# Weight requests, the last two down tiles, the sample's copy and six output tiles placed anew in a four-layer trunk

**Profiler page.** How to read it: one execution, slowest core, us unless ns; L and a number is a source line. 1 busy time by engine, 2 the same in 40 slices (tenths; PEclk the granted TensorE clock), 3 DMA queues, 4 the chain that set the end, 5 groups by cost and what they waited for, 6 DMA issues and landing times.

```text
span 2687.0 us, 44779 instructions; the slowest of 8 cores (2664.8 to 2687.0 us)
## 1 busy us (share of the span) xinstructions
PE 2628.8 (98%) x14372; PEld 1404.4 (52%) x14544; DVE 1858.2 (69%) x1991; ACT 1327.0 (49%) x2239; POOL 1215.8 (45%) x1773
## 2 busy tenths in 40 slices
PE   7999889999999999999999999999999999999998
PEld 4554334665555444566465544456546554445653
DVE  6988654775588875577468887457747888746764
ACT  6775432553466543355256754245426665424542
POOL 6874332442567443344266644234426754424431
PEclk9999999999999999999999999999999999999999
DMA  9879966844835886774483688486456476938432
GB/s 215 167 152 144 147 120 147 159 68 111 165 95 135 166 166 123 151 130 72 114 180 95 136 166 167 108 178 97 71 139 142 118 169 137 171 91 173 72 71 88
DMA packets 221365, 356.97 MB, mean 133 GB/s; under 512 B 141584, under 2 KB 142736, under 8 KB 221136
## 3 DMA queue, kind: packets, MB, share of 16 engines
q0 software_dynamic: 45504, 164.12, 37.2%
q1 hardware_dynamic: 175488, 189.71, 28.5%
q10 hardware_dynamic: 144, 0.26, 0.0%
HBM read 415.79 MB, written 69.84 MB: 181 GB/s over the span
## 4 chain that ended last, share of the span: by engine, by line
PE 88%; SPq 4%; DVE 3%; DMA 2%; issue 2%; POOL 1%; ACT 1%; DVEq 0%; POOLq 0%; ACTq 0%
PE psum_all L708 24%; PE psum_all L652 22%; PE psum_all L687 18%; PE psum_all L578 14%; PE psum_all L624 7%; SPq L1542 2%; DMA sb_sm<-sb_hs 2%; SPq L1523 1%; PE psum_all L648 1%; PE psum_all L591 0%; PE psum_all L599 0%; PE psum_all L601 0%; DVE sb_hs L1011 0%; DVE sb_r L1112 0%; DVE sb_r L1080 0%
## 5 line engine op out<-in xcount | busy, mean ns | idle before, releaser
L1404 POOL TENSOR_TENSOR sb_r<-sb_r 128x1024 bf16<-128x1024 f32 (+1 forms) x176 | 426.7, 2424 | 699.6 <-DVE sb_r L1156 389.7
L708 PE MATMUL psum_all<-sb_h,sb_w 128*128 128x366 bf16 x4224 | 656.5, 317 | 0.0
L687 PE MATMUL psum_all<-sb_h,sb_w 128*128 128x512 bf16 x2760 | 615.5, 381 | 19.6 <-DVE sb_r L1145 9.5
L652 PE MATMUL psum_all<-sb_w,sb_r 128*128 128x512 bf16 x2713 | 595.8, 379 | 3.5 <-issue 0.6
L708 PEld LDWEIGHTS psum_all<-sb_h,sb_w 128*128 128x128 bf16 x4224 | 408.6, 97 | 247.8
L578 PE MATMUL psum_all<-sb_h,sb_w 128*128 128x364 bf16 (+3 forms) x3072 | 489.8, 313 | 5.8 <-DVE sb_r L1102 2.9
L687 PEld LDWEIGHTS psum_all<-sb_h,sb_w 128*128 128x128 bf16 x2816 | 275.7, 98 | 353.3 <-issue 27.5
L652 PEld LDWEIGHTS psum_all<-sb_w,sb_r 128*128 128x128 bf16 x2772 | 270.9, 98 | 327.2 <-issue 1.6
L578 PEld LDWEIGHTS psum_all<-sb_h,sb_w 128*128 128x128 bf16 x3072 | 298.9, 98 | 174.3 <-issue 11.9
L1152 DVE SCALAR_TENSOR_TENSOR sb_r<-psum_all,sb_vec,sb_r 128x1092 f32<-128x1092 f32 (+2 forms) x224 | 244.4, 1109 | 147.4 <-ACT sb_r L917 147.3
L900 ACT ACTIVATE sb_r<-psum_all,sb_vec 128x1024 f32<-128x1024 f32 x176 | 195.5, 1112 | 256.6 <-PE psum_all L687 251.7
(11 more groups left out here) (96 smaller groups left out, 2258.9 us busy)
## 6 DMA issues: line engine op xcount, KB each, us to landing
sb_w<-wts POOLq DMA_DIRECT2D x312, 512.0 KB, 9.1
res<-sb_x SPq DMA_DIRECT2D x112, 512.0 KB, 3.7
sb_x<-res SPq DMA_DIRECT2D x112, 512.0 KB, 5.4
sb_x<-xp SPq DMA_DIRECT2D x32, 512.0 KB, 9.3
sb_g<-gains SPq DMA_DIRECT2D x16, 512.0 KB, 8.3
yp<-sb_x SPq DMA_DIRECT2D x15, 512.0 KB, 2.9
sb_h<-sb_hs SPq DMA_TRANSPOSE x120, 3.4
res<-sb_x SPq DMA_DIRECT2D x7, 256.0 KB, 4.9
```

The lines of the kernel that those rows point to most:

```text
L652: m = pe.i.matmul(bank(2 * k + hf, 0, 512, p), src[kt].ap(a - base, a - base + p), w.ap(c0, c0 + 512), start=kt == 0, stop=kt == NPAIR - 1)
L687: m = pe.i.matmul(bank(ua_pair[l, i, t_] * 2 + c, 0, 512), w.ap(c0, c0 + 128), hv[kt].ap(512 * c, 512 * c + 512), start=kt == 0, stop=kt = ...
L708: m = pe.i.matmul(bank(k, 0, CB + 2), w.ap(c0, c0 + 128), hv[kt].ap(a - 2, a + CB), start=kt == 0, stop=kt == KT - 1)
L1404: pool.i.tensor_tensor(dst, b_r[:, g:g + n], b_r[:, v:v + n], ALU.mult).then_inc(P_GATE.h, P_GATE.up((l, blk, i)))
```

**Timings so far.**

- median of 3 runs: 2989.86 us (2681.94 to 3051.22)
- profiled execution, device time: 2688.91 us
- its span, slowest core (core 4): 2687.0 us
- TensorE matmul busy: 2628.8 us (98%)
- VectorE, ScalarE, GpSimd busy: 1858.2 us (69%), 1327.0 us (49%), 1215.8 us (45%)
- HBM read, written: 415.79 MB, 69.84 MB

**Computes.**

```python
for l in range(4):                                   # D = 1024, D_FF = 2816
    h = rmsnorm(x, g_pre_mix)
    v, gb, gc, u = split(h @ w_in)                   # 512 columns each
    ya = (trailing_means(v) - v) @ pool_mix * scale  # 4 groups of 128, windows 2, 4, 8, 16
    yb = gb * causal_dwconv3(gc * u)
    mix = concat(head_rmsnorm(ya), head_rmsnorm(yb)) @ w_out
    x = x + rmsnorm(mix, g_post_mix)
    h = rmsnorm(x, g_pre_ffn)
    g, v = split(causal_dwconv3(h @ w_up))           # 2 x 2816 columns
    f = (silu(g) * v) @ w_down
    x = x + rmsnorm(f, g_post_ffn)
y = rmsnorm(x, g_final)
# also returned: the last rows of v, gc*u and h @ w_up of each layer and stream
```

**Change tried.** Output tile 11 leaves the z stage; tiles 11 to 16 follow up pairs 0 to 5. The last two down tiles of each half run unit by unit together (not in the last half of the last layer), their residuals and norms come in the next stage. GpSimd asks for weights in other places: two at each of parts 20 to 23, two at up pairs 6 to 9, and nine during the joint down tiles; at the start one after the first tile of x. ScalarE copies the sample's turned tile after down tile 3 instead of up pair 15. The order in which slots are reused follows (`O_FREED`).

```diff
-MIX_STEPS = [(12, 13, ..., 21, 22, 23)] + [(10, 11, ..., 17, 19, 20, 22, 23)] * 3
-NMIX = 12
-UP_STEPS = {1: 12, 3: 13, 5: 14, 7: 15, 9: 16}
-O_FREED = 10
-UP_TWO = (12, 13, 14, 15, 16, 17, 18, 19)
-UP_POSTS = {0: (11,), 2: (12,), 4: (13,), 6: (14,), 8: (15,), 10: (16,)}
-UP_NORMS = {0: (10,), 1: (11,), 3: (12,), 5: (13,), 7: (14,), 9: (15,), 11: (16,)}
+MIX_STEPS = [(12, 13, ..., 21, 23)] + [(10, 11, ..., 17, 19, 20, 23)] * 3
+NMIX = 11
+UP_STEPS = {0: 11, 1: 12, 2: 13, 3: 14, 4: 15, 5: 16}
+O_FREED = 6
+UP_TWO = (6, 7, 8, 9)
+UP_POSTS = {0: (10,), 1: (11,), 2: (12,), 3: (13,), 4: (14,), 5: (15,), 6: (16,)}
+UP_NORMS = {0: (9,), 1: (10,), 2: (11,), 3: (12,), 4: (13,), 5: (14,), 6: (15,), 7: (16,)}
...
-    return [(l - 1, "d", 15)] if p == 5 else []
+    return [(l - 1, "d", DB_TILES[p - 6])] if p in (4, 5) else []
...
-SAMPLE_PAIR = 15
+SAMPLE_TILE = 3
...
+            def down_two(us, ks):
+                l = us[0][0]
+                blk, src, base = ("a", act_a, 0) if us[0][2] < 8 else ("b", act_b, HB)
+                for u, k in zip(us, ks):
+                    pairs_of[u] = k
+                    own(2 * k, D_POST, u)
+                    own(2 * k + 1, D_POST, u)
+                for ui in range(NPAIR // 2):
+                    q = unit_no(l, "d" + blk, ui)
+                    pe.wait_ge(W_IN[W_SLOT[q]], q)
+                    w = wslot[W_SLOT[q]]
+                    for u, k in zip(us, ks):
+                        a, p = tile_col(u[2])
+                        for kt in (2 * ui, 2 * ui + 1):
+                            pe.wait_ge(P_GATE, (l, blk, kt))
+                            for hf in range(2):
+                                c0 = kt % 2 * D + hf * 512
+                                m = pe.i.matmul(bank(2 * k + hf, 0, 512), src[kt].ap(a - base, a - base + p),
+                                                w.ap(c0, c0 + 512), start=kt == 0, stop=kt == NPAIR - 1)
+                        if ui == NPAIR // 2 - 1:
+                            m.then_inc(O_MM.h, O_MM.up(u))
+                            release[q] = (O_MM, u)
+                        elif u == us[1]:
+                            m.then_inc(D_UNIT.h, D_UNIT.up(q))
+                            release[q] = (D_UNIT, q)
...                                                      # run_pe
-                for t in DA_TILES:
-                    down_product((l, "d", t), UP_PAIRS[turn_of % 4], t == DA_TILES[-1])
+                for t in DA_TILES[:-2]:
+                    down_product((l, "d", t), UP_PAIRS[turn_of % 4], False)
                     turn_of += 1
+                down_two([(l, "d", t) for t in DA_TILES[-2:]], [UP_PAIRS[(turn_of + k) % 4] for k in range(2)])
...
+                if l + 1 < L:
+                    down_two([(l, "d", t) for t in DB_TILES[-2:]], DB_PAIRS[-2:])
...                                                      # run_act, behind down tile 3
+                    if t == SAMPLE_TILE:
+                        sample_in((l, "o", 16))
...                                                      # run_dve, half b
                 for i in range(NPAIR):
-                    up_older_taps_b(l, i, 0)
-                    if i == 0:
-                        pre_norm((l, "d", DA_TILES[-1]))
-                    up_older_taps_b(l, i, 1)
+                    for t_ in range(2):
+                        up_older_taps_b(l, i, t_)
+                        if i == 0:
+                            residual((l, "d", DA_TILES[t_ - 2]))
+                        if i == 2:
+                            pre_norm((l, "d", DA_TILES[t_ - 2]))
...                                                      # run_pool, start
+            pool.wait_ge(X_IN[0], ("i", 0, 0))
+            weights(1)
             root(("i", 0, 0), "pre")
-            pool.wait_ge(X_IN[1], ("i", 0, 1))
-            weights(2)
...
-                    if p > 20:
-                        weights(1)
+                    if p >= 20:
+                        weights(2)
...                                                      # down, either half
+                root((l, "d", DA_TILES[-3]), "post")
+                weights(1)
+                root((l, "d", DA_TILES[-3]), "pre")
+                weights(9)
                 root((l, "d", DA_TILES[-2]), "post")
```

More of the change, by code:

```diff
@@ L168 @@
 PART_AT = [{cj: p for p, cj in enumerate(PARTS[l])} for l in range(L)]
-MIX_STEPS = [(12, 13, 14, 15, 16, 17, 18, 19, 20, 21, 22, 23)] + [(10, 11, 12, 13, 14, 15, 16, 17, 19, 20, 22, 23)] * 3
-NMIX = 12
-UP_STEPS = {1: 12, 3: 13, 5: 14, 7: 15, 9: 16}
-O_FREED = 10
-UP_TWO = (12, 13, 14, 15, 16, 17, 18, 19)
-UP_POSTS = {0: (11,), 2: (12,), 4: (13,), 6: (14,), 8: (15,), 10: (16,)}
-UP_NORMS = {0: (10,), 1: (11,), 3: (12,), 5: (13,), 7: (14,), 9: (15,), 11: (16,)}
+MIX_STEPS = [(12, 13, 14, 15, 16, 17, 18, 19, 20, 21, 23)] + [(10, 11, 12, 13, 14, 15, 16, 17, 19, 20, 23)] * 3
+NMIX = 11
[4 more added lines that the diff above has]
+UP_NORMS = {0: (9,), 1: (10,), 2: (11,), 3: (12,), 4: (13,), 5: (14,), 6: (15,), 7: (16,)}
 def out_tile(l, p):
@@ L193, in up_tiles @@
     return [(l, "o", t) for t in table.get(i, ())]
-INIT_STEPS = {4: (6,), 5: (7,), 6: (8,), 7: (9,), 8: (10,), 9: (11,), 10: (12,), 11: (13,), 12: (14,), 13: (15, 16)}
+INIT_STEPS = {3: (6,), 4: (7,), 5: (8,), 6: (9,), 7: (10,), 8: (11,), 9: (12,), 10: (13,), 11: (14,), 12: (15, 16)}
 def late_squares(l, p):
@@ L222, in norm_order @@
         us += [(l, "o", t) for t in range(NT)]
-        us += [(l, "d", t) for t in DA_TILES + DB_TILES[:-1]]
-    return us + [(L - 1, "d", DB_TILES[-1])]
+        us += [(l, "d", t) for t in DA_TILES + DB_TILES[:-2]]
+    return us + [(L - 1, "d", t) for t in DB_TILES[-2:]]
 NORMS = norm_order()
@@ L751, in run_pe @@
                     up_product_b(l, i, 1)
[L752 to L756, removed]
+                for t, k in zip(DB_TILES[:-2], DB_PAIRS):
+                    down_product((l, "d", t), k, False)
+                if l + 1 < L:
+                    down_two([(l, "d", t) for t in DB_TILES[-2:]], DB_PAIRS[-2:])
+                else:
+                    down_product((l, "d", DB_TILES[-2]), DB_PAIRS[-2], False)
+                    last_product(LAST, DB_PAIRS[-1])
         ua_pair = {}
@@ L977, in run_act @@
                     silu(l, "a", i)
-                    if i == SAMPLE_PAIR:
-                        sample_in((l, "o", 16))
-                for t in DA_TILES[:-1]:
+                for t in DA_TILES[:-2]:
                     squares_post((l, "d", t))
                     squares_pre((l, "d", t))
+                    if t == SAMPLE_TILE:
+                        sample_in((l, "o", 16))
+                squares_post((l, "d", DA_TILES[-2]))
                 squares_post((l, "d", DA_TILES[-1]))
                 for i in range(NPAIR):
-                    up_taps_b(l, i, 0)
-                    if i == 0:
-                        squares_pre((l, "d", DA_TILES[-1]))
-                    up_taps_b(l, i, 1)
+                    for t_ in range(2):
+                        up_taps_b(l, i, t_)
+                        if i == 1:
+                            squares_pre((l, "d", DA_TILES[t_ - 2]))
                     silu(l, "b", i)
-                for t in DB_TILES[:-1]:
+                for t in DB_TILES[:-2]:
                     squares_post((l, "d", t))
                     squares_pre((l, "d", t))
+                squares_post((l, "d", DB_TILES[-2]))
+                if l == L - 1:
+                    squares_pre((l, "d", DB_TILES[-2]))
                 squares_post((l, "d", DB_TILES[-1]))
@@ L1193, in run_dve @@
                 for p in range(NPART):
-                    if p == 22:
-                        head_norm(l, p - 3, 1)
-                        head_norm(l, p - 3, 0)
                     if p:
@@ L1200, in run_dve @@
                         pooling(l, p - 1)
-                    if p >= 3 and p != 22:
+                    if p >= 3:
                         head_norm(l, p - 3, 1)
@@ L1207, in run_dve @@
                     gated_u(l, p)
-                    if l and p == 1:
-                        residual((l - 1, "d", DB_TILES[-1]))
+                    if l and p in (3, 4):
+                        residual((l - 1, "d", DB_TILES[p - 5]))
                     if p:
@@ L1247, in run_dve @@
                     pre_norm((l, "d", t))
+                post_gain((l, "d", DA_TILES[-2]))
                 post_gain((l, "d", DA_TILES[-1]))
-                residual((l, "d", DA_TILES[-1]))
                 for i in range(NPAIR):
-                    up_older_taps_b(l, i, 0)
-                    if i == 0:
-                        pre_norm((l, "d", DA_TILES[-1]))
-                    up_older_taps_b(l, i, 1)
-                for t in DB_TILES[:-1]:
+                    for t_ in range(2):
+                        up_older_taps_b(l, i, t_)
[3 more added lines that the diff above has]
+                            pre_norm((l, "d", DA_TILES[t_ - 2]))
+                for t in DB_TILES[:-2]:
```

(49 more changed lines are left out.)

**Outcome.** New time over old: 1.0112, so slower.

| | before | after |
|---|---|---|
| median of all 19 runs of each | 2695.38 us | 2714.49 us |
| lowest | 2667.80 us | 2703.95 us |
| ratio after to before, undisturbed runs | | 1.0112 (95% interval 1.0080 to 1.0145) |
| profiled execution, device time | 2688.91 us | 2713.89 us |
| span of the slowest, of the fastest core | 2687.0, 2664.8 us | 2712.1, 2698.4 us |

The kernel became 1.1% slower, about 30 us by the ratio; that is within 2%, but clear of noise, and it lies above the forecast range of 2664 to 2702 us. Executions in which one die ran some hundred microseconds longer are in the medians and not in the ratio.

A forecast was written before the change was run, and what follows sets the result against it. TensorE was held hardly to wait from the second layer. Pair waits of 12 us less 1 us at the start put a clean core at 2678 us, the slowest at about 2684 us; forecast 2683 us, range 2664 to 2702.

The forecast's parts named there:

- a clean core: A core without late transfers: device time forecast to go from about 2667 to 2678 us.
- The wait: Joint down tiles of the first half: next up product needs PSUM pair 3; near 3 us a layer, 12 us in all.
- three terms of the sum: Clock behind the pause, counted at nothing; kernel start, 1 us won; six output tiles in a row, nothing.
- First step: Behind the joint down tiles: TensorE restarts near 3 us, 12 us over four layers, nothing added for a slower clock.
- Second step: Kernel start: first weight unit asked for after one tile of x, travelling alone, and first norms: 1 us won.
- Third step: First ten up pairs: six output tiles in a row, counted at nothing in the sum.
- far rival: Six output tiles starve TensorE 11 us every layer, weights or norms late: near 2740 us; chance of over 2% slower 0.04.
- The disturbed core: Core 4, 2687.0 us, late transfers: later sample copy saves up to 9.5 us, earlier requests some of 6.4 us.

**Why the prediction was wrong.**

**The main cause.** The change costs about 34 us on a clean core (2664.8 to 2698.4 us). Some 20 of them come from one side effect: a sixth output tile among the up pairs moves the rotation of PSUM pairs by one, the second of the two joint down tiles lands in pair 3, and the first up product of the next stage needs pair 3 at once. TensorE waits 3.33 us in every layer, and after most of these waits works at half clock for a while. With other pairs for those two tiles, and nothing else changed, the fastest core took 2678.5 us, and the two stages around the wait lost 18.6 us on it.

**The wait: foreseen, and nearly its size.** The prediction named pair 3, the two squares and the two gains, 3 us a layer and 12 us in all. Measured: 3.33 us and 13.3 us, 14.0 us with what the stage loses around it.

**The steps that failed: three terms of the sum.** The forecast for a clean core was 11 us more, the 12 of the wait less 1 at the start; it became about 34. The clock behind the wait stood in the sum at nothing (measured 7.4 us on core 0, 4.6 us on core 7), the start at 1 us won (measured 4.2 to 5.4 us lost), and the six tiles in a row at nothing (measured about 8 us). Each of them alone would have left the forecast of 2683 us below the 2702 us at which its range ends; together they did not.

**First step: the wait was priced by its idle time alone.** TensorE came out of it at half clock, 0.50 in the 2.5 us from its restart, and the 1056 matmuls behind it took 1.4 to 2.9 us longer in each layer of core 0. By the Trainium skill ("TensorE: Matmul & The Clock Gate", section "What's actually happening") "the default state is throttled, and activity releases the throttle", and the trace agrees: granted clock 0.50 behind the pause, and 1.00 in the same stretch once the pause was taken away. But of the 32 waits on the eight cores 6 left the clock at 1.00, so the second price came in most cases, not in all.

**Second step: the start, wrong in sign.** The prediction counted 1 us won, since the first weight unit is asked for earlier and travels alone. It travels among the tiles of x, for which ScalarE waits: 7.5 us in the first 80 us before, 13.3 us after. The prediction also passed over the squares of x, moved one part earlier: ScalarE stood 2.44 us for a tile not yet there, with the head logs behind it, TensorE 2.38 us for those, and its next 24 matmuls took 5.27 instead of 3.74 us. Putting both back, and nothing else, took 4.2 to 5.4 us off the first layer on the least disturbed core; which of the two costs how much was not separated. What the earlier requests did win is small: TensorE's waits for weight units, 0.8 to 2.1 us on seven cores before and 6.4 us more on core 4, are gone on all eight. ScalarE takes its instructions in order, so the logs behind the early square waited for that square's data.

**Third step: six tiles in a row, seen only as a far rival.** The prediction held that this could starve TensorE by 11 us a layer through weights or norms, and otherwise counted nothing. (Four times 11 us on 2683 us are 2727 us, not its 2740 us, and not 2% over the kernel before.) In the second to fourth layer of core 0 the z stage and up of half a are 1.2 to 1.7 us longer than before, and over all layers about 8 us go to it beside the start. It is neither weights nor norms: VectorE is 2.3 us idle in each such pair, until GpSimd, which first does the previous pair's gate, has the root of the tile. So a pair takes 11.1 us there and 10.4 us on TensorE, and after six pairs in a row the lag has used up the spare PSUM banks: TensorE waits up to 0.7 us at a time, 6.0 us in all. The busy time alone, 8.8 us of VectorE a pair, would have fitted. With one tile every second pair (17.3 us on both) the lag is caught up. With the output tiles put back among z parts and up pairs, and the doubled requests behind them, these waits were gone, and the fastest core took 2665.6 us, 12.9 us below the kernel with only the PSUM pairs exchanged (9.3 us on the same core of both). Two other cores of that die then waited 11.1 and 9.3 us for weight units, so this is not free either.

**The disturbed core.** The prediction took up to 9.5 us off the slowest core for the sample's later copy, and so held the slowest some 6 us above a clean core (2684 and 2678 us). It lies 13.7 us above the fastest after the change (2712.1 and 2698.4 us), against 22.2 us before. But these are different disturbances: before, ScalarE stood 16.8 us for the sample's transposed tile, a wait that is on no core after; after, it was a VectorE wait of 12.5 us for a tile of the residual in the third layer, which stopped TensorE for 12.0 us. Before, only one of eight cores had the first wait, so one execution of each cannot say what the later copy saved; it was not tried alone.

The sum as it should have been, for a clean core: 14 us in and around the wait, 7 for the clock behind it (1.7 to 8.5 by core), 5 for the start, 8 for the six tiles, 34 us against the forecast's 12 less 1.

**What to carry to other kernels.**

When buffers are dealt out by a running count, one more item upstream moves every later item to another buffer: list who gets which bank at each stage's edge before moving work between stages. Behind two tiles that end together two squares and two gains stood here before the last bank was free, so give such tiles the banks that the next stage wants last. And price a pause of TensorE with the slow stretch behind it, and a ring of engines by its cycle time, not by the busy time of its slowest member.

**What the hardware showed.**

- Behind a pause of 3.3 us the granted clock was 0.50 for the first 2.5 us and 0.89 in the next 2 us; it fell so after 26 of 32 such pauses in one execution. The others left it at 1.00, with 41 matmuls instead of 31 in the same 6.68 us of busy time.
- A shorter pause can do it too, and need not: after 2.38 us TensorE came back at half clock on core 0 (granted clock 0.50 from 46.5 to 49.5 us, 24 matmuls in 5.27 us), after 2.22 us at the same place on core 2 it did not (24 in 3.74 us).
- The pauses of up to 0.7 us in half a (15 on core 0) show no such effect: in the 23 us that hold the four of the first layer TensorE was busy for 21.1 us at clock 1.00.
- On one chip four cores took 2694.7 to 2701.1 us in the kernel before, and the other four at most 2671.3 us, in the same executions; small changes have to be read core by core there. On core 0 of the kernel with the output tiles put back the granted clock was 0.81 from 213 to 219 us, with TensorE busy for all of the 6.00 us.
